# Order of work on VectorE and ScalarE in three places of a two-block kernel: a norm's first variance, the rests of y, the last head of a sparse attention

### What does this kernel compute?

```python
def rms_norm(x, g, eps):
    xf = x.astype(jnp.float32)
    y = xf * lax.rsqrt(jnp.mean(xf * xf, axis=-1, keepdims=True) + eps)
    return (y * g.astype(jnp.float32)).astype(x.dtype)

def first_block(...):
        ...
        y = jnp.einsum('bsd,de->bse', merged, w_out[l])
        x = x + rms_norm(y, g_post[l], NORM_EPS)
    return x

def second_block(...):
        ...
        h = rms_norm_2(x, norm_mix[l])
        proj = h @ w_in[l]
        qa, ka, va, qg, kg, vg, glr, rg = jnp.split(proj, offsets, axis=-1)
        o_a = moba_attention(...)
        ...
        o_g = rms_norm_2(o_g, g_norm[l]).reshape(B, T, G_WIDTH) * jax.nn.silu(rg)
        x = x + jnp.concatenate([o_a, o_g], axis=-1) @ w_out[l]
        h = rms_norm_2(x, norm_xattn[l])
        m = rms_norm_2(mem, norm_mem[l])
        qx = (h @ w_xq[l]).reshape(B, T, X_HEADS, X_HEAD_DIM)
        kx, vx = jnp.split(m @ w_xkv[l], 2, axis=-1)
        ...
```

### What was edited?

Three places change; no operation is added or left out.

1. In the first pair of tiles behind the first block, gaining and summing are two functions now, and VectorE takes the variance of tile 0 between gaining tile 1 and summing it, and norms tile 0 ahead of the next rest of weights.
2. In the sparse attention, VectorE makes the rests of y number 8 to 11 behind the reciprocal of the same step, so behind the rest of the turned probabilities; they stood right behind the maximum.
3. For the last sparse head, ScalarE copies the lower half out of the bank and splits the last tile of y ahead of the squares of the memory, and VectorE adds and splits it ahead of the memory's variances; before, both came last.

```diff
--- before.py
+++ after.py
@@ -1990,11 +1990,13 @@
                     split_y(8 + m - 17, 4 + m - 17)
 
             def moba_out(h):
+                stacked_out("moba_pv", B["z_2"])(h)
                 if h == 7:
+                    after_vector(G["moba_pv"][7])
+                    split_y(15, 3)
                     act.wait_ge(mem_in_s, 48)
                     for t in range(2):
                         square_sum(Q0["mem"] + t, N0["mem"] + t, B["mem_m"][:, t, :], B["junk_m"][:, :])
-                stacked_out("moba_pv", B["z_2"])(h)
                 if h == 6:
                     after_vector(G["moba_pv"][5])
                     for k in range(3):
@@ -2020,8 +2022,6 @@
             attention("moba", 32, lambda m: probs_hi(R0["moba"] + m, m, G["moba_pv"]), moba_exps, moba_out,
                       moba_fill, lambda end: 2 if end < 20 else 1, moba_first,
                       (moba_split(0), moba_split(1)))
-            after_vector(G["moba_pv"][7])
-            split_y(15, 3)
             load(B["gain2"][:, 1, :], row("norm_xattn_2"), gain_in[3])
             load(B["gain2"][:, 0, :], row("norm_mlp_2"), gain_in[4])
             turned_tile_hi("mem", 0, B["mem_hi"])
@@ -2542,10 +2542,12 @@
                 after_scalar(g)
                 dve.tensor_tensor(B["y_m"][:, t, c], bank(g), B["gain"][:, 0, c], ALU.mult).then_inc(dve_evac, 1)
 
-            def x1_sum(t):
+            def x1_gained(t):
                 after_scalar(G["out1"][4 + t])
                 variance(N0["post"] + t, halves=2, done=post_var)
                 gained(1, t)
+
+            def x1_sum(t):
                 dve.wait_ge(post_root, t + 1)
                 dve.wait_ge(dve_evac, DN[G["out1"][4 + t]])
                 x, r = B["x_m"][:, t, :], N0["post"] + t
@@ -2557,10 +2559,6 @@
                 dve.wait_ge(sq_done, Q0["mix"] + t + 1)
                 variance(N0["mix"] + t)
 
-            def x1_norm(t):
-                x1_variance(t)
-                x1_normed(t)
-
             def x1_normed(t):
                 normed("mix", t, B["y_m"][:, t, :], B["x_m"][:, t, :], B["gain"][:, 1, :], NT)
 
@@ -2569,15 +2567,20 @@
             for t in range(NT):
                 gained(0, t)
             next_lo("out1", 3)
-            for t in range(2):
-                x1_sum(t)
+            x1_gained(0)
+            x1_sum(0)
+            x1_gained(1)
+            x1_variance(0)
+            x1_sum(1)
+            x1_normed(0)
             next_lo("out1", 4)
-            for t in range(2):
-                x1_norm(t)
+            x1_variance(1)
+            x1_normed(1)
             for t in range(2):
                 turned_tile_lo("mix", t, B["h_hi"], B["h_lo"])
                 next_lo("out1", 5 + t)
             for t in range(2, 4):
+                x1_gained(t)
                 x1_sum(t)
             x1_variance(2)
             next_lo("out1", 7)
@@ -2731,8 +2734,11 @@
                     gla_gate(m - 3)
                 if m == 6:
                     next_lo("va2", 3)
-                if 18 <= m < 22:
-                    split_y(8 + m - 18, 4 + m - 18)
+
+            def moba_invert(m):
+                invert(S0["moba"] + m)
+                if 17 <= m < 21:
+                    split_y(8 + m - 17, 4 + m - 17)
 
             def moba_fill(k):
 
@@ -2755,19 +2761,19 @@
                 return f
 
             def moba_out(h):
+                stacked_out("moba_pv", B["z_2"])(h)
                 if h == 7:
+                    split_y(15, 3)
                     for t in range(2):
                         dve.wait_ge(sq_done, Q0["mem"] + t + 1)
                         variance(N0["mem"] + t)
-                stacked_out("moba_pv", B["z_2"])(h)
                 if h == 6:
                     for k in range(3):
                         split_y(12 + k, k)
 
-            attention("moba", 32, moba_max, lambda m: probs_lo(R0["moba"] + m, m), lambda m: invert(S0["moba"] + m),
+            attention("moba", 32, moba_max, lambda m: probs_lo(R0["moba"] + m, m), moba_invert,
                       moba_out, moba_fill, lambda end: 3 if end < 26 else 2 if end < 28 else 1,
                       (moba_split(0), moba_split(1), moba_split(2)))
-            split_y(15, 3)
             for t in range(2):
                 normed("mem", t, B["mem_m"][:, t, :], B["mem_m"][:, t, :], B["gain_m"][:, :])
 
```

### What does the profiler show before the change?

How to read it: one execution, slowest core, us unless ns; L and a number is a source line. 1 busy time by engine, 2 the same in 40 slices (tenths; PEclk the granted TensorE clock), 3 DMA queues, 4 the chain that set the end, 5 groups by cost and what they waited for, 6 DMA issues and landing times.

```text
span 1212.6 us, 16119 instructions
## 1 busy us (share of the span) xinstructions
PE 1189.5 (98%) x6066; PEld 988.9 (82%) x6066; DVE 734.9 (61%) x1116; ACT 618.6 (51%) x1043; POOL 150.3 (12%) x233
## 2 busy tenths in 40 slices
PE   8999999999999999999999999999999999999997
PEld 6788788678888888888788798888898888888885
DVE  5556567754333465775277676355647758559478
ACT  5556586666333245632566454343456355454463
POOL 3023224320000011000033100010001010000011
PEclk8999999999999999999999999999999999999999
DMA  5422233214433425342112345222286463653732
GB/s 181 104 68 53 53 105 105 52 36 111 115 87 104 166 78 176 88 140 70 52 54 105 124 137 174 87 72 68 87 242 141 138 153 91 211 119 85 210 70 87
DMA packets 151738, 133.33 MB, mean 110 GB/s; under 512 B 5297, under 2 KB 124145, under 8 KB 151666
## 3 DMA queue, kind: packets, MB, share of 16 engines
q1 hardware_dynamic: 144688, 113.39, 31.2%
q0 software_dynamic: 3456, 12.58, 5.5%
q10 hardware_dynamic: 3522, 6.39, 1.6%
HBM read 115.55 MB, written 4.22 MB: 99 GB/s over the span
## 4 chain that ended last, share of the span: by engine, by line
PE 89%; DVE 6%; ACT 3%; issue 1%; DMA 1%; SPq 0%; POOL 0%; POOLq 0%; ACTq 0%; DVEq 0%
PE lin L928 23%; PE lin L930 23%; PE lin L929 23%; PE tr L1107 2%; PE sc L930 2%; PE sc L929 2%; PE sc L928 2%; PE tr L1100 1%; DVE w_lo L2252 1%; PE sc L1117 1%; PE tr L928 1%; PE tr L929 1%; PE tr L930 1%; PE sc L1119 1%; DVE neg_max L2277 1%
## 5 line engine op out<-in xcount | busy, mean ns | idle before, releaser
L928 PE MATMUL lin<-h_hi,w_hi 128*128 128x512 f32 (+1 forms) x824 | 317.2, 385 | 0.4 <-DVE v_hl L2333 0.4
L930 PE MATMUL lin<-h_hi,w_lo 128*128 128x512 f32 (+1 forms) x824 | 309.5, 376 | 0.0
L929 PE MATMUL lin<-h_lo,w_hi 128*128 128x512 f32 (+1 forms) x824 | 309.1, 375 | 0.0
L2252 DVE TENSOR_TENSOR w_lo<-w_raw,w_hi 128x1024 fp32r<-128x1024 f32 x160 | 195.7, 1226 | 150.8 <-ACT w_hi L1542 149.9
L1542 ACT ACTIVATE w_hi<-w_raw 128x1024 fp32r<-128x1024 f32 x162 | 170.7, 1056 | 141.6 <-PE lin L930 53.8
L930 PEld LDWEIGHTS lin<-h_hi,w_lo 128*128 128x128 f32 x824 | 155.1, 188 | 28.4
L928 PEld LDWEIGHTS lin<-h_hi,w_hi 128*128 128x128 f32 x824 | 155.3, 189 | 27.8 <-issue 0.6
L929 PEld LDWEIGHTS lin<-h_lo,w_hi 128*128 128x128 f32 x824 | 155.5, 189 | 24.8 <-issue 0.2
L2277 DVE TENSOR_REDUCE neg_max<-sc 128x1 f32<-128x128 f32 (+3 forms) x112 | 52.4, 478 | 72.9 <-PE sc L1119 52.7
L2252 DVE TENSOR_TENSOR u_lo<-u_raw,u_hi 128x256 fp32r<-128x256 f32 (+2 forms) x48 | 37.3, 777 | 71.0 <-ACT u_hi L2151 38.5
L1584 ACT ACTIVATE p<-sc,neg_max 128x128 f32<-128x128 f32 (+1 forms) x80 | 42.2, 527 | 69.7 <-DVE neg_max L2277 69.3
(11 more groups left out here) (363 smaller groups left out, 2315.2 us busy)
## 6 DMA issues: line engine op xcount, KB each, us to landing
w_raw<-in_w_in SPq DMA_DIRECT2D x74, 512.0 KB, 3.9
w_raw<-in_w_up SPq DMA_DIRECT2D x32, 512.0 KB, 4.3
wd_b<-in_w_down SPq DMA_DIRECT2D x24, 512.0 KB, 5.2
w_raw<-in_w_out SPq DMA_DIRECT2D x16, 512.0 KB, 3.6
w_raw<-in_w_xkv SPq DMA_DIRECT2D x16, 512.0 KB, 3.9
x_m<-in_x SPq DMA_DIRECT2D x8, 512.0 KB, 6.0
w_raw<-in_w_branch SPq DMA_DIRECT2D x8, 512.0 KB, 4.0
w_raw<-in_w_xq SPq DMA_DIRECT2D x8, 512.0 KB, 3.8
```

Of the source, the lines that this page charges most:

```text
L928: pe.matmul(o, lh, rh, start=start, stop=False)
L929: pe.matmul(o, lh, rl, start=False, stop=False)
L930: return pe.matmul(o, ll, rh, start=False, stop=stop)
L2252: return dve.tensor_tensor(out, x, as_f32(hi), ALU.subtract)
```

### How fast was the old version?

| what | us |
|---|---|
| median of 3 runs (lowest to highest) | 1217.49 (1216.93 to 1217.54) |
| the profiled execution's own time | 1214.45 |
| its span in the trace | 1212.6 |
| TensorE matmul busy in the span | 1189.5 (98%) |
| VectorE busy | 734.9 (61%) |
| ScalarE busy | 618.6 (51%) |
| GpSimd busy | 150.3 (12%) |
| all waits of TensorE for a turn of probabilities on `pt_lo`, 10 of them | 5.4 |
| its wait on `y_m`, 1 | 1.1 |
| its wait on `y_lo`, 1 | 0.9 |

### Did it help?

The kernel needs nearly the same time, 0.17% less.

| | before | changed |
|---|---|---|
| median of 14 runs each, us | 1217.38 | 1214.5 |
| lowest to highest, us | 1214.08 to 1218.72 | 1213.29 to 1215.31 |
| ratio to before, 95% interval | | 0.9983 (0.9976 to 0.999) |
| profiled execution, its own time, us | 1214.45 | 1214.58 |
| its span, us | 1212.6 | 1212.6 |

The two profiled executions have the same span all the same. That must be understood first, or each reading of the two traces would be off.

A forecast was written before the change was run, and what follows sets the result against it. TensorE, busy 98% of the span, was taken to set the end, so only its idle time could return: 0.9 + 0.68 + 0.9 = 2.5 us, less 0.1 for returning waits, giving 1215.1 us, range 1214.3 to 1216.4.

The forecast's parts named there:

- the last sparse head: Behind the last sparse head: taken from its bank at once, done before 688.75, so TensorE's whole 0.90 us wait goes.
- less 0.1: Sum of the three gains: 0.1 us taken off for waits that come back in a shifted attention.
- within the 0.2%: Whole kernel: time changes by no more than the 0.2% bound (1215.06 us); chance 0.52, against 0.46 for faster.
- two new waits that were feared: At out2g and the second tile's turn: about 1.5 us each, outweighing the gain, time about 1218.0 us; slower had 0.02.
- the first norm: Tile 0's norm, TensorE idle 1.13 us: norm about 0.9 us earlier, 0.2 us of the wait staying.
- the forecast overlap: First norm: with variance ahead of the second sum, the root runs beside it and the norm follows directly; about 0.9 us.
- The rests of y behind the turned rests: Sparse attention, a turn waiting 0.91 us: swapping the rest of y behind the turned probabilities' rest frees 0.68 us.
- Nothing was given back later: Behind each of the three places: TensorE has almost no other wait in which the gain could sink.

### Why was the prediction right, and where its terms were off?

The forecast was 1215.1 us, with 1214.3 to 1216.4 as the range, by giving back idle time of TensorE at three places: 0.9 + 0.68 + 0.9 us, less 0.1. The measured median is 1214.5 us against 1217.38, and the ratio 0.9983 (0.9976 to 0.999) is 2.1 us (1.2 to 2.9), within the 0.2% to which the forecast gave 0.52. Each of the three reorderings shortened the wait that it was meant for, and neither of the two new waits that were feared (of the projection on the moved rests of y, of the second tile's turn) is in the trace. The sum came out because one term was too small and two too large, which is luck in part, and at the first norm the forecast overlap did not hold.

**Main cause: the last sparse head.** More than half of the gain comes from taking the last head out of its bank, adding and splitting it before the memory is squared. With that reordering alone the kernel took 1215.15 us, 0.9991 of before (0.9981 to 1.0001, so the time alone leaves room for no gain), and the stretch from the last head to the turn of the memory fell from 13.42 to 12.18 us in the traces (13.64 in the one trace of before). The prediction took 0.90 us, the wait as the trace shows it. The size is 1.24 us, because a wait in a pipelined engine is not counted from the shown end of the last product: starts that are 0.23 us apart became 1.28 us apart, and the next one came 0.10 us late, 1.15 us in all. A second stop, TensorE's fourth product waiting for the head's bank, was overlooked; it is small and not in every execution (0 to 0.2 us), as the kernel shows in which the head is taken out of its bank and added early but split late: it gave 0.60 us in its trace, of which 0.55 were the wait on the last rest of y, down from 0.90 to 0.35.

**The rests of y behind the turned rests: 0.68 us forecast, 0.4 to 0.55 found.** The forecast was that putting the rest of y behind the rest of the turned probabilities frees all of its 0.68 us. The swap takes one operation of VectorE out of the turn's way, and no new wait appears for the moved rests. But the wait only fell from 0.91 to 0.67 us, and a stop of 0.2 us one step earlier went. The moved operation is still done by VectorE before the next step's maximum, in a stretch in which VectorE does not stand idle, so part of it comes back. In the traces the attention took 77.52 to 77.62 us in all four kernels with the swap, and 78.01 to 78.12 in the four without it; no time shows it (with the swap alone 0.9997, 0.9986 to 1.0008).

**The first norm: 0.9 us forecast, 0.46 found. This is the step that failed.** It said that the root (GpSimd's, for tile 0) would run beside VectorE's second sum and the norm follow that sum at once. It does run beside it, and takes 1.56 us instead of 0.55 us. The sum is over two tensors in SBUF (1.28 us, 439.66 to 440.94), and the root, begun at 439.79, ends at 441.35, 0.41 us behind the sum. With only this norm reordered the root took 1.57 us; with one more wait in the changed kernel, by which VectorE stands still until the root is done, it took 0.55 us. So the sum holds the root up (the sum itself stays at 1.28 us), and the overlap on which the 0.9 us rested is worth little: with the wait TensorE stood idle 0.85 us, without it 0.67, before the change 1.13. Most of the gain, 0.27 of 0.46 us, is there without any overlap (1.25 against 1.52 us from TensorE's last product to the turn). A 0.28 us rest of weights, which stood between sum and variance, is behind the norm now, which the forecast did not count; how much of the gain comes from that was not tried by itself. The Trainium skill, page "SBUF — State Buffer", section "Who interferes with whom", states that a VectorE instruction with two SBUF inputs contends with a GpSimd instruction that reads SBUF; by that rule the root waits for the sum, and these traces agree (1.56 us beside the sum, 0.55 us without it, and 0.55 us beside a VectorE operation with one of its two inputs in SBUF). The profile of before has such roots too:

```profile
454.70 1.97 POOL L781 TENSOR_TENSOR rstd<-var,minus_half 128x1 f32<-128x1 f32 x2 [1.49 <-DVE var L2232]
...
1206.57 1.27 DVE L3021 SCALAR_TENSOR_TENSOR x_res<-x_res,rstd,gain 128x1024 f32<-128x1024 f32 x1
1206.73 1.52 POOL L781 TENSOR_TENSOR rstd<-var,minus_half 128x1 f32<-128x1 f32 x1 [1.81 <-DVE var L2232]
```

The first row is two roots, which would be 1.1 us at 0.55 us each; here VectorE splits weights (1.22 us, two tensors in SBUF) from 454.53. The last is a single root of 1.52 us beside the same kind of operation as the sum. The price stood in the profile before the prediction was made.

**The sum by the traces** is 0.46 + 0.5 + 1.24 = 2.2 us, inside the measured 1.2 to 2.9 us. The kernel with the rests of y and the last head moved, and the first norm as before, took 1215.35 us, 0.9986 (0.9977 to 0.9995), 1.7 us less than before, against 0.5 + 1.24 = 1.74 by the traces.

**Nothing was given back later**: from the turn of the memory to TensorE's last product the traces of before and after both take 505.51 us. That is as forecast; in the six other traces it is 505.51 to 505.85 us.

**What the medians hide.** The times of one kernel lie up to 4.6 us apart (before: 1214.08 to 1218.72 us). Two things make up most of it, and both go with TensorE's clock. In the first 17 us full products start 0.43 us apart (as they do at the lower clock) up to some time between 13 and 16.7 us, by the trace, and 0.23 us apart behind it; the later that time, the later the last product ahead of the first norm starts, between 440.60 and 442.28 us. And in six of the eight traces (one of each kernel here) TensorE runs at its lower clock from about 476 us on, which makes the stretch from the first norm to the attention 166.04 to 166.09 us long and not 164.45 to 164.49: 1.6 us. The trace of before is one of the two without it, the changed kernel's is not, and so both spans are 1212.6 us. With the first norm put back as it was, the lower clock was there all the same (0.59 over 3.5 us), so the reordered norm is not needed for it. But it may make it more frequent: by an estimate (the least time of each kernel with the stretch, worked out from its trace and compared with its single times), 20 of 67 executions of the kernel before were without the stretch, and none of the 24 of the two kernels that have the reordered norm and no added wait. If so, the 0.46 us of the norm are paid back in part by a stretch of 1.6 us that comes more often, which would fit the ratio of 1.0 (0.9991 to 1.0009) measured with only the norm reordered. What decides whether it comes stays open.

### What carries over to other kernels?

Compare two traces of one engine by the starts of the same instructions, stage by stage, and not by their spans: parts of 0.5 and 0.46 us, which the medians could not show, repeat there within some 0.1 us. Count a wait of a pipelined engine from start to start, less the usual distance, which made 1.15 us of a shown 0.90. And before a small GpSimd operation is put beside one of VectorE, look in the trace for one that already runs beside the same kind of VectorE operation: its duration there, and not the one when alone, is the price.

### What did the runs show of the hardware that was not expected?

- GpSimd's root of a 128x1 tile took 0.55 us alone, 0.55 us beside a VectorE operation on one PSUM and one SBUF tensor, and 1.52 to 1.57 us beside one of 1.27 to 1.28 us on two SBUF tensors that had started 0.12 to 0.16 us before it. That operation itself stayed at 1.27 to 1.28 us.
- TensorE fell to its lower clock near 476 us while the trace shows it busy without a gap. What it did just before were products of 16 and 32 partitions (rows of the trace of before, where the clock stayed up):

```profile
473.11 1.98 PE L1305 MATMUL lin<-g_lr,g_up 16*128 16x512 f32 x4
...
475.02 0.81 PE L1310 MATMUL lin<-one_hot,rp_table 32*8 32x384 f32 x2
```

  The granted clock over 476.0 to 479.5 us was 0.55 to 0.71 in six traces and 1.00 in two, with the same products ahead of it in all; that the thin products bring it on was not tried. The Trainium skill, page "TensorE: Matmul & The Clock Gate", Part 1, has a clock that is set by how busy the array has been recently and has two levels; the starts of full products in these traces, 0.23 us apart at 1.00 and 0.43 us apart in the low stretch, agree with two levels.
